# FFN weights rounded by a transfer and their low part made by an adding transfer, in a hybrid decoder step

### What is the reference?

```python
def conv_ffn(x, prev, w_up, conv_w, conv_b, w_down):     # D_MODEL 1024, D_FF 3072, 512 + 32 tokens
    u, state = causal_dwconv(x @ w_up, conv_w, conv_b, prev)
    return (jax.nn.gelu(u[..., :D_FF]) * u[..., D_FF:]) @ w_down, state
```

### What was edited?

For the 144 chunks of the two FFNs, GpSimd issues a transfer from the weight stream straight into the HI ring, with float32r as its destination type, so that the transfer rounds. ScalarE writes the negative of HI into LO. GpSimd then issues a second transfer of the same chunk with an add into LO, which gives W - HI. TensorE waits for that transfer. RAW, the rounding copy and VectorE's subtraction are left to the other 79 chunks, and SyncE's two loops over the stream become a list of those chunks.

```diff
 RAWS, SLOTS, AHEAD = 2, 4, 3
+IN_FFN = [any(C0[f"ffn{i}"] <= c < C0[f"proj{i}"] for i in (0, 1)) for c in range(N_CHUNKS)]
+
+
+def count(flags, c):
+
+    return sum(1 for x in flags[:c + 1] if x)
+
+
+SPLIT_HERE = [c for c in range(N_CHUNKS) if not IN_FFN[c]]
+RAW_SLOT = {c: i % RAWS for i, c in enumerate(SPLIT_HERE)}
+RAW_TURN = {c: i // RAWS + 1 for i, c in enumerate(SPLIT_HERE)}
 
 
 def taken(o):
@@ -253,6 +264,8 @@
 
         raw_landed = [sem(f"raw_landed{i}") for i in range(RAWS)]
         hi_ready, lo_ready = sem("hi_ready"), sem("lo_ready")
+        minus_hi, hi_landed = sem("minus_hi"), [sem(f"hi_landed{i}") for i in range(SLOTS)]
+        lo_landed = [sem(f"lo_landed{i}") for i in range(SLOTS)]
         tile_done = sem("tile_done")
         act_took, dve_took = sem("act_took"), sem("dve_took")
         act_chain, dve_chain, pool_chain = sem("act_chain"), sem("dve_chain"), sem("pool_chain")
@@ -477,19 +490,52 @@
                 eng.wait_ge(tile_done, O0["rec"])
 
 
+        def ring_turn(c):
+
+            return count(IN_FFN[c % SLOTS::SLOTS], c // SLOTS)
+
         def split_hi(act, c, t=None):
             s = c % SLOTS
-            act.wait_ge(raw_landed[c % RAWS], dyn(16 * (c // RAWS + 1), t, 16 * 24 // RAWS))
+            at = slice(s * CH, (s + 1) * CH)
+            if IN_FFN[c]:
+                act.wait_ge(hi_landed[s], 16 * ring_turn(c))
+                nc.scalar.activation(LO[:, at], HI[:, at].bitcast(F32), ACT.Copy, scale=-1.0).then_inc(minus_hi, 1)
+                return
+            act.wait_ge(raw_landed[RAW_SLOT[c]], 16 * RAW_TURN[c])
             if c >= SLOTS:
-                act.wait_ge(tile_done, dyn(LAST_USER[c - SLOTS] + 1, t, 24))
-            nc.scalar.activation(HI[:, s * CH:(s + 1) * CH], RAW[:, (c % RAWS) * CH:(c % RAWS + 1) * CH],
-                                 ACT.Copy).then_inc(hi_ready, 1)
+                act.wait_ge(tile_done, LAST_USER[c - SLOTS] + 1)
+            nc.scalar.activation(HI[:, at], RAW[:, RAW_SLOT[c] * CH:(RAW_SLOT[c] + 1) * CH], ACT.Copy).then_inc(hi_ready, 1)
 
         def split_lo(dve, c, t=None):
+            if IN_FFN[c]:
+                return
             s = c % SLOTS
-            dve.wait_ge(hi_ready, dyn(c + 1, t, 24))
-            nc.vector.tensor_tensor(LO[:, s * CH:(s + 1) * CH], RAW[:, (c % RAWS) * CH:(c % RAWS + 1) * CH],
+            dve.wait_ge(hi_ready, c + 1 - count(IN_FFN, c))
+            nc.vector.tensor_tensor(LO[:, s * CH:(s + 1) * CH], RAW[:, RAW_SLOT[c] * CH:(RAW_SLOT[c] + 1) * CH],
                                     HI[:, s * CH:(s + 1) * CH].bitcast(F32), ALU.subtract).then_inc(lo_ready, 1)
+
+        def load_hi(pool, c, t=None):
+
+            if not IN_FFN[c]:
+                return
+            s = c % SLOTS
+            pool.wait_ge(tile_done, LAST_USER[c - SLOTS] + 1)
+            pool.dma_start(HI[:, s * CH:(s + 1) * CH], a["w_stream"][c * P:(c + 1) * P, :]).then_inc(hi_landed[s], 16)
+
+        def add_weights(pool, c, t=None):
+
+            if not IN_FFN[c]:
+                return
+            s = c % SLOTS
+            pool.wait_ge(minus_hi, count(IN_FFN, c))
+            pool.dma_start(LO[:, s * CH:(s + 1) * CH], a["w_stream"][c * P:(c + 1) * P, :], accum_op=ALU.add)\
+                .then_inc(lo_landed[s], 16)
+
+        def weights_ready(eng, c):
+            if IN_FFN[c]:
+                eng.wait_ge(lo_landed[c % SLOTS], 16 * ring_turn(c))
+            else:
+                eng.wait_ge(lo_ready, c + 1 - count(IN_FFN, c))
 
         class Splits:
 
@@ -520,17 +566,10 @@
                 sp.dma_start(X[:, cols], a["x"][:, cols]).then_inc(x_landed[i], 16)
             load(1, 1)
 
-            def stream(r):
-                for k in range(RAWS):
-                    sp.wait_ge(lo_ready, RAWS * r + (k + 1 - RAWS))
-                    sp.dma_start(RAW[:, k * CH:(k + 1) * CH],
-                                 W[bass.ds((RAWS * r + k) * P, P), :]).then_inc(raw_landed[k], 16)
-
-            r0 = C0["w_out"] // RAWS
-            with sp.Fori(1, r0) as r:
-                stream(r)
-            for c in range(r0 * RAWS, (r0 + 1) * RAWS):
-                sp.wait_ge(lo_ready, c + 1 - RAWS)
+            for i, c in enumerate(SPLIT_HERE):
+                if i < RAWS:
+                    continue
+                sp.wait_ge(lo_ready, i + 1 - RAWS)
                 if c == C0["w_out"]:
                     sp.wait_ge(page_landed, 16)
                     sp.wait_ge(s_done, FIRST_PART[56])
@@ -541,12 +580,7 @@
                     sp.wait_ge(s_done, FIRST_PART[64])
                     for bb in range(4):
                         sp.dma_start(CACHE1[1][:, bb * 1024:(bb + 1) * 1024], a["cache_win"][4 + bb]).then_inc(win_landed, 16)
-                load(c, c % RAWS)
-            with sp.Fori(r0 + 1, N_CHUNKS // RAWS) as r:
-                stream(r)
-            for c in range(N_CHUNKS // RAWS * RAWS, N_CHUNKS):
-                sp.wait_ge(lo_ready, c + 1 - RAWS)
-                load(c, c % RAWS)
+                load(c, RAW_SLOT[c])
 
             def store(c0, c1):
                 sp.dma_start(outs["y"][:, c0:c1], X[:, c0:c1]).then_inc(y_out, 16)
@@ -565,6 +599,7 @@
         def _(pool):
             g = nc.gpsimd
             chain = Chain(pool, pool_chain)
+            highs, lows = Splits(pool, load_hi), Splits(pool, add_weights)
             pool.dma_start(PAGE[:, :], a["pages"]).then_inc(page_landed, 16)
             pool.dma_start(PAR[:, :], a["params"]).then_inc(par_landed, 16)
             pool.wait_ge(page_landed, 16)
@@ -664,15 +699,20 @@
             g.memset(SMALL[:, 502:503], 0.0).then_inc(phase_end, 1)
 
             def tail(layer, ph):
-                base_a = taken(O0[f"ffn{layer}"])[1] - 1
+                base, base_a = O0[f"ffn{layer}"], taken(O0[f"ffn{layer}"])[1] - 1
 
                 at_phase(pool, ph)
                 pool.dma_start(ST[:, :], a["ffn_state"][layer]).then_inc(st_landed, 16)
                 pool.dma_start(PRAW[:, :], a["p"][layer]).then_inc(p_landed, 16)
                 pool.wait_ge(st_landed, 16 * (layer + 1))
                 nb = 48 * layer
+                highs.after(base - 1)
+                lows.after(base - 1)
                 for t in range(3):
                     for n in range(16):
+                        if t == 0:
+                            highs.after(base + n, more=1)
+                            lows.after(base + n)
                         f = (n // 2) if n % 2 == 0 else 24 + n // 2
                         e = EXT[:, (n % 4) * U:(n % 4 + 1) * U]
                         es = e[:, 2 + SEQ:U].rearrange("p (b c) -> p b c", b=NB)
@@ -692,6 +732,11 @@
                         g.tensor_scalar(cv, e[:, 0:UO], CWS[:, 4 * (n % 4):4 * (n % 4) + 1],
                                         CWS[:, 4 * (n % 4) + 3:4 * (n % 4) + 4], ALU.mult, ALU.add)\
                             .then_inc(tap0_done, 1)
+                        highs.after(base + 24 * t + n, more=1)
+                        lows.after(base + 24 * t + n)
+                    for n in range(16, 24):
+                        highs.after(base + 24 * t + n, more=1)
+                        lows.after(base + 24 * t + n)
                 chain.n += 3 * 48
                 chain.sync()
                 pool.dma_start(outs["ffn_conv"][layer], CS[:, :]).then_inc(out_dma, 16)
@@ -2080,7 +2125,7 @@
                 return ring[:, at:at + P]
 
             def chunk_ready(c, t=None):
-                pe.wait_ge(lo_ready, dyn(c + 1, t, 24))
+                weights_ready(pe, c)
 
             def ready(o, c, t=None):
 
```

### What does the profiler show before the change?

How to read it: one execution, slowest core, us unless ns; L and a number is a source line. 1 busy time by engine, 2 the same in 40 slices (tenths; PEclk the granted TensorE clock), 3 DMA queues, 4 the chain that set the end, 5 groups by cost and what they waited for, 6 DMA issues and landing times.

```text
span 1598.8 us, 31456 instructions
## 1 busy us (share of the span) xinstructions
PE 1561.7 (98%) x12506; PEld 1526.9 (96%) x12506; DVE 1009.9 (63%) x1644; ACT 721.5 (45%) x1321; POOL 322.7 (20%) x742
## 2 busy tenths in 40 slices
PE   8999899988999999999999999999999999999999
PEld 8999787868999999999999999999999999999999
DVE  3346788874887445535567787868873455355684
ACT  4445677863444324314334537744443333144352
POOL 4702344420154012102210000002530121022000
PEclk9999999998999999999999999999999999999999
DMA  7746000053222222222232222242222222222322
GB/s 271 146 103 225 1 1 1 18 180 98 78 82 91 93 80 93 86 100 80 84 106 87 80 80 80 92 135 67 92 81 93 88 86 93 82 91 93 104 67 96
DMA packets 42635, 148.01 MB, mean 93 GB/s; under 512 B 6432, under 2 KB 8752, under 8 KB 42176
## 3 DMA queue, kind: packets, MB, share of 16 engines
q1 hardware_dynamic: 36864, 125.58, 24.4%
q0 software_dynamic: 5632, 20.48, 3.7%
HBM read 140.57 MB, written 9.10 MB: 94 GB/s over the span
## 4 chain that ended last, share of the span: by engine, by line
PE 87%; DVE 7%; ACT 3%; issue 2%; DMA 0%; POOL 0%; ACTq 0%; DVEq 0%
PE PS L2098 77%; PE PS L2262 2%; PE PS L2149 1%; PE PS L2150 1%; PE PS L2224 1%; ACT ARENA L867 1%; DVE SMALL L1399 1%; PE PS L2397 1%; DVE LO L491 1%; DVE PTSL L1239 1%; PE PS L2215 1%; DVE X L1705 1%; PE PS L2216 1%; DVE ARENA L1788 0%; ACT HI L485 0%
## 5 line engine op out<-in xcount | busy, mean ns | idle before, releaser
L2098 PE MATMUL PS<-XH,HI 128*128 128x272 f32 (+1 forms) x1936 | 406.5, 291 | 9.4 <-DVE XL L1239 8.6
L2098 PE MATMUL PS<-XH,LO 128*128 128x272 f32 (+1 forms) x1936 | 402.9, 289 | 0.0
L2098 PE MATMUL PS<-XL,HI 128*128 128x272 f32 (+1 forms) x1936 | 402.3, 288 | 0.0
L485 ACT ACTIVATE HI<-RAW 128x1024 fp32r<-128x1024 f32 x223 | 235.3, 1057 | 255.1 <-PE PS L2098 227.9
L491 DVE TENSOR_TENSOR LO<-RAW,HI 128x1024 fp32r<-128x1024 f32 x223 | 274.4, 1231 | 104.0 <-ACT HI L485 94.4
L2098 PEld LDWEIGHTS PS<-XH,HI 128*128 128x128 f32 x1936 | 306.9, 189 | 11.0 <-DVE LO L491 8.7
L2098 PE MATMUL PS<-GH,HI 128*128 128x272 f32 (+1 forms) x1504 | 313.7, 290 | 0.9 <-DVE LO L491 0.6
L2098 PE MATMUL PS<-GH,LO 128*128 128x272 f32 (+1 forms) x1504 | 311.1, 288 | 0.0
L2098 PE MATMUL PS<-GL,HI 128*128 128x272 f32 (+1 forms) x1504 | 310.5, 288 | 0.0
L2098 PEld LDWEIGHTS PS<-XL,HI 128*128 128x128 f32 x1936 | 305.9, 189 | 0.1
L2098 PEld LDWEIGHTS PS<-XH,LO 128*128 128x128 f32 x1936 | 304.7, 189 | 0.0
(11 more groups left out here) (384 smaller groups left out, 1900.1 us busy)
## 6 DMA issues: line engine op xcount, KB each, us to landing
RAW<-in_w_stream SPq DMA_DIRECT2D x223, 512.0 KB, 3.3
ARENA<-in_cache_cmp POOLq DMA_DIRECT2D x32, 128.0 KB, 3.2
out_win_old<-in_win_copy POOLq DMA_DIRECT2D x1, 4064.0 KB, 17.3
X<-in_x SPq DMA_DIRECT2D x4, 544.0 KB, 7.4
X<-in_x POOLq DMA_DIRECT2D x1, 2176.0 KB, 8.4
ARENA<-in_cache_sel POOLq DMA_DIRECT2D x16, 128.0 KB, 2.9
ARENA<-in_cache_win POOLq DMA_DIRECT2D x4, 512.0 KB, 5.3
SEL<-in_cache_sel SPq DMA_DIRECT2D x16, 128.0 KB, 2.0
```

The lines of the kernel that those rows point to most:

```text
L485: nc.scalar.activation(HI[:, s * CH:(s + 1) * CH], RAW[:, (c % RAWS) * CH:(c % RAWS + 1) * CH], ACT.Copy).then_inc(hi_ready, 1)
L2098: ins = mm(PS[0:rows, b + h, 0:width], w[:, 0:rows], cols(part, h), start=first and len(parts) == 2 and n == 0, stop=last and len(parts) == 1)
```

### How fast was the old version?

| what | value |
|---|---|
| time, median of 3 | 1600.86 us |
| span of the profiled execution (its own time is not listed apart from it) | 1598.8 us |
| PE busy | 1561.7 us, 98% |
| DVE, ACT, POOL busy | 1009.9, 721.5, 322.7 us |
| ACT, HI from RAW, 223 times | 235.3 us, 1057 ns each |
| DVE, LO from RAW and HI, 223 times | 274.4 us, 1231 ns each |
| chain that ended last | PE 87%, DVE 7%, ACT 3%, issue 2% |

### Faster or slower?

The edit cost 1.0% of the run time.

The changed kernel took 1617.17 us in the median of four runs (1614.9 to 1620.07), against 1601.03 us (1600.57 to 1602.89) for the kernel before. The ratio is 1.0101, with a 95% interval of 1.0087 to 1.0116: slower by about 16 us. The profiled execution took 1614.9 us, with a span of 1613.1 us; the span before was 1598.8 us, so 14.3 us can be followed in the two traces.

The account below looks back on a forecast made before the run. The prediction took TensorE to bound the kernel where the change acts. It added 4 us at the two FFN entries and 1 to 2 us of small waits to 1600.9, giving 1606 us, range 1599.5 to 1655.

Parts of the forecast that it names:

- TensorE bounds the FFN, so the freed VectorE gives nothing: Between 476 and 829 us TensorE is always busy, hiding VectorE's lost subtractions; two FFN entries give back at most 1.2 us.
- The steady stretch hides both transfers: Plain and adding transfer fill 5 to 6 of a tile's 6.0 us of all DMA engines, mostly hidden.
- Small waits where the down-projection begins: TensorE waits briefly for transfers where each down-projection begins, 1 to 2 us.
- The entry loses about 2 us in each FFN: At the entry the seventh chunk's transfer lands at 462 to 463 instead of 460.8 us; 4 us in all.
- The sum: 1600.9 us plus 4 at the entries plus 1 to 2 of waits, about 1606; slower by over 0.2% given 0.63.
- The two tails: ScalarE negates soon enough and the transfer lands within 4 us, leaving 1600 us; or every tile waits, far above 1650 us.
- The other tail: The adding transfer takes over 6 us of the DMA engines and every tile waits for it, far above 1650 us.

### Why was the prediction right in its direction and short in its size?

**Main cause.** The changed kernel is slower because, at the entry of each FFN, the low half of a chunk is ready only 7.3 us after the issue of an adding transfer, where a VectorE subtraction of 1.2 us had made it, and that issue stood at places in the program that gave it too little lead: 3.5 us for the seventh chunk, where the steady stretch gives about 11. TensorE waited 4.0 and 4.6 us for the seventh chunk and 1.9 and 0.6 us for the first, and each long wait was followed by a stretch at a lower clock. With the same 288 transfers and the entry's adds issued up to 6 us sooner, the kernel took 1600.89 us against 1600.8 before, so neither the adds nor their load cost time elsewhere; with a plain second transfer, without the add, it took 1602.65.

**TensorE bounds the FFN, so the freed VectorE gives nothing: right.** VectorE's busy time fell from 1009.9 to 843.0 us, and the steady stretch of the FFN held 2808 matmuls in 353 us against 2815 before.

**The steady stretch hides both transfers: right.** The forecast was 5 to 6 us of all DMA engines in the 6.0 us of a tile. Measured: a share of 0.82, so 4.9 us, of which a plain transfer takes 1.6 and the adding one twice that. The Trainium skill, on the page "Collectives: The Full Stack" (section "The bandwidth ceiling: the fold count and why AG ≠ RS ≠ AR"), says of the ring of a reduce-scatter that its add needs two source reads and so gets about half the rate of a copy; here too, outside a collective, the shares of 0.82 with and 0.55 without the add give a factor of two.

**Small waits where the down-projection begins: wrong.** No wait for an added low half was seen outside the entries. The 1 to 2 us set down for them were not there.

**The entry loses about 2 us in each FFN: the step that failed, in size.** The place and the chunk were right: the seventh chunk, 4.0 and 4.6 us in the profile. Less the 0.58 us there before, and with 1.7 us for the clock behind each, this comes to 5.1 and 5.7 us where 2 had been put. By the forecast's own terms, a negation at 456 to 457 us and 5 to 6 us to landing give 461 to 463 us, of which it took the upper half. The term was too small for three reasons.
- The adding transfer was put at 5 to 6 us to landing. It took 7.3 in the median, 7.5 there and 8.2 at the same place in the second FFN. It goes out 0.66 us (in the steady stretch 1.1 us) behind a rounding transfer of the same size; with the order of the two turned round the add lands in 5.4 us and the rounding transfer in 6.2 instead of 4.3. So about 1.9 us of the 7.3 go with the rounding transfer just ahead, by this comparison.
- The negation was put at 456 to 457 us, with the issue right behind. It ended at 457.5 us, and GpSimd first finished its tap (457.7) and issued the rounding transfer, so the add left at 458.31.
- The clock was left out. After each long wait TensorE ran at a lower granted clock for a few us (0.57 of full from 466 to 470 us, where 21 matmuls went through instead of 32), which cost 1.7 us each time. TensorE's busy time rose by 4.0 us for the same work; the other 0.6 us arose in the first 400 us, ahead of the FFNs.

**Missed altogether: the first chunk.** GpSimd issues in order. It waited for the slot of the third chunk until 413.7 us before it issued the first chunk's add, although the first chunk had been negated by 408.5 us. The lead was 6.1 us, and TensorE waited 1.9 us in the first FFN, 0.6 us in the second. With that add moved ahead of the third chunk's rounding transfer the wait was gone. The forecast put nothing for it.

**The sum.** Waits of 1.9, 4.0, 0.6 and 4.6 us are 11.1; less twice the 0.58 us that were there before, 9.9; with 4.0 us of longer busy time, 13.9 of the 14.3 us between the two spans. The medians differ by 16.1 us: the profiled execution was the fastest of four. The other three are up to 5 us longer; their mean granted clocks are listed as 0.994, 0.993 and 0.993 against 0.995, and 0.002 of 1615 us at full clock would be some 3 us. Where in them the clock was lower no trace here shows. With a forecast of 1606 and a measured 1617.17 us the direction was right, and so was the place; the size was a third of what was measured (5 us against 16).

**The two tails.** No loss at all was forecast for the case that the add lands within 4 us. No run shows that case; the nearest, a plain second transfer of 4.6 us, left waits of 1.2 and 1.3 us and a time of 1602.65 us, 1.9 us above the kernel before it. The other tail, every tile waiting for the add, did not come at this load. A change of order in GpSimd's program, each add issued ahead of the next rounding transfer, brought it by another way: 1909.13 us.

### What carries over to other kernels?

When a compute instruction on a hidden engine is replaced by a transfer, throughput is not the only question, and here it was the lesser one: look for the place with the least lead between the earliest issue and the use, and compare it with the time to landing under load. An engine that issues transfers in order passes on every wait that stands ahead of them in its program, so each transfer belongs right behind what it needs. And before two dependent transfers change places on one issuing engine, follow the loop through the ring once round: with one order both fit in 6.0 us a tile, with the other a turn took 8.45 us.

### What did the runs show of the hardware?

- An adding transfer of 512 KB occupies the DMA engines for twice the time of a plain one (with a rounding one beside it, shares of 0.82 and 0.55 per tile of 6.0 us, and 0.27 for one plain transfer alone), and lands in 5.4 us when it is the first of the two transfers, in 7.3 us when issued 0.7 to 1.1 us behind a rounding one.
- Of the two transfers that GpSimd issues close together here it is the second that pays: 4.3 and 7.3 us in one order, 5.4 and 6.2 in the other. The Trainium skill, "DMA: Bandwidth & Descriptors", section "Two DMAs through the same engine are not ordered", says that descriptors within one queue of an engine start in order, but that an earlier one need not have finished writing when a later one completes. The medians fit the first half; the second no run here shows.
- After waits of 4.0 and 4.6 us the granted clock of TensorE was at its lower level, 1.2 GHz, for about three microseconds (0.50 from 467 to 469 us), and 1.7 us of work were lost each time, some two fifths of the wait itself. After single waits of 1.9 and 1.3 us it stayed at full; where waits of 1.7 us on average came at most tiles, it was 0.90 of full over 100 us.
